# Index scores summed over heads in four column tiles, with a five-instruction opening of each threshold search

## The edit

The queries of the index are stored so that one stationary operand holds 4 heads x 32 tokens instead of 1 head x 128 tokens. The products then lie with heads and tokens together on the partitions, and one matmul of the head sum contracts over 4 heads x 32 tokens into 32 tokens. Four of them, one for each quarter of the tokens, write the partitions 0, 32, 64 and 96 of the same bank and sit in the column tiles of the array. A chunk still has 16 of them, with 128 x 32 stationary operands; they are issued when four heads are ready. The weights are rearranged once (4 copies on GpSimd, 16 small DMAs), and a block's stationary operands come from one multiplication instead of 16. The relu buffers are four instead of three. The opening of a search has five instructions instead of eleven: the maximum, the minimum of the first 256 keys alone, and three small ones. Four more score items, and the opening of block 2, go into the projection stage, whose other items are spread up to one group earlier.

```diff
-            def head_sum(k, col):
-                n, h = k // 16, k % 16
...
-                pe.matmul(ps[1][:, 0:ncol], lhsT=Dg[p % 2][:, h, :], rhs=col,
-                          start=h == 0, stop=h == 15 and not has_mask).then_inc(s_dgm, 1)
+            def quad_sums(n, c4, cols):
...
+                for q in range(4):
+                    ins = pe.matmul(ps[1][32 * q:32 * q + 32, 0:ncol], lhsT=Dg[p % 2][:, 4 * q + c4, :], rhs=cols[q],
+                                    start=c4 == 0, stop=c4 == 3 and not has_mask, tile_position=(0, 32 * q))
+                if c4 == 3:
+                    ins.then_inc(s_dgm, 1)
...
-                        h = it[1] % 16 + e
-                        ins = pe.matmul(dst[:, e * ncol:(e + 1) * ncol], lhsT=QIT[:, h // 2, TORD[p] * 128:(TORD[p] + 1) * 128],
-                                        rhs=KIT[:, h % 2, k0:k0 + ncol], start=True, stop=True)
+                        c4, q = (it[1] % 16 + e) // 4, (it[1] % 16 + e) % 4
+                        ins = pe.matmul(dst[:, e * ncol:(e + 1) * ncol], lhsT=QIT[:, c4 // 2, TORD[p], q, :],
+                                        rhs=KIT[:, c4 % 2, k0:k0 + ncol], start=True, stop=True)
...
-                    for e in range(it[2]):
-                        head_sum(it[1] + e, Rh[ORD[i] % 3][:, e * ncol:(e + 1) * ncol])
+                    c = it[1] % 16
+                    if it[2] == 4:
+                        quad_sums(n, c // 4, [Rh[ORD[i] % 4][:, q * ncol:(q + 1) * ncol] for q in range(4)])
+                    elif c % 4 == 2:
+                        quad_sums(n, c // 4, [Rh[(ORD[i] - 1 + q // 2) % 4][:, (q % 2) * ncol:(q % 2 + 1) * ncol] for q in range(4)])
...
             def bisect_open(p):
...
-                v.tensor_reduce(out=bis[:, 0:1], in_=B_[:, 0:nk], axis=AX.X, op=ALU.max)._wait_ge(s_isev, chunk_base[p + 1])
-                chain(v.tensor_tensor(out=t256, in0=B_[:, nk - 256:nk], in1=pmask[:, par * 256:(par + 1) * 256], op=ALU.add))
-                chain(v.tensor_reduce(out=bis[:, 1:2], in_=t256, axis=AX.X, op=ALU.min))
-                chain(v.tensor_reduce(out=bis[:, 2:3], in_=B_[:, 0:nk - 256], axis=AX.X, op=ALU.min))
...
+                v.tensor_reduce(out=bis[:, 0:1], in_=B_[:, 0:nk - 255], axis=AX.X, op=ALU.max)._wait_ge(s_isev, chunk_base[p + 1])
+                chain(v.tensor_reduce(out=bis[:, 1:2], in_=B_[:, 0:256], axis=AX.X, op=ALU.min))
+                chain(v.tensor_scalar(out=bis[:, 5:6], in0=bis[:, 0:1], scalar1=bis[:, 1:2], scalar2=1.0 + 2.0 ** -10,
+                                      op0=ALU.subtract, op1=ALU.mult))
+                chain(v.scalar_tensor_tensor(out=Wt, in0=pow2, scalar=bis[:, 5:6], in1=pow2e, op0=ALU.mult, op1=ALU.add))
+                chain(v.tensor_tensor(out=bis[:, 6:7], in0=bis[:, 0:1], in1=Wt[:, 0:1], op=ALU.subtract))
...
+    n_ahead = 4
+    n_tail_items += n_ahead
...
+    search_at[len(units) - 1] = [("open", 2, 0)]
```

More of the change, by code:

```diff
@@ L122, in build_program @@
     WIDX = sb([128, 9, 16], F32)
+    WR = WIDX[:, 0:8, :].rearrange("p i c -> p (i c)").rearrange("p (q x) -> p q x", q=4)
     eps_t = sb([128, 1], F32)
@@ L129, in build_program @@
     Wt = sb([128, KBIS], F32)
+    pow2e = sb([128, KBIS], F32)
     o_QT = cur[0]
@@ L136, in build_program @@
     o_QIT = cur[0]
-    QIT = sb([128, 8, 1024], BF16)
+    QIT = sb([128, 2, 8, 4, 128], BF16)
     o_QTend = cur[0]
@@ L236, in build_program @@
     Q64 = R6.sb([128, 2, 8, 2, 4], BF16)
-    zs = R6.sb([128, 8], F32)
+    I4 = R6.sb([128, 32], BF16)
+    W2 = att.rearrange("p (h x) -> p h x", h=4)
     R2 = Region()
@@ L256, in build_program @@
     R2 = Region(o_xs)
-    Dg = [R2.sb([128, 16, 128], BF16) for _ in range(2)]
+    Dg = [R2.sb([128, 16, 32], BF16) for _ in range(2)]
+    Rh.append(R2.sb([128, 1024], BF16))
     IS1 = R2.sb([128, 512], F32)
@@ L261, in build_program @@
     R2 = Region(o_rope)
-    t256 = R2.sb([128, 256], F32)
     NB1 = R2.sb([128, 512], BF16)
@@ L453, in build_program @@
     for i_ in range(n_tail_items):
-        pos_ = i_ * (4 * (len(groups) - 1 - n_tail)) // n_tail_items
+        pos_ = i_ * (4 * (len(groups) - 2 - n_tail)) // n_tail_items
         tail_at[n_tail + pos_ // 4][pos_ % 4].append(i_)
@@ L458, in build_program @@
     search_at = [[] for _ in units]
-    tail_pieces = [("open", 0)] + [("step", k_) for k_ in range(KBIS)] + [("mask", 0)]
+    search_pieces = [("open", 1, 0)] + [("step", 1, k_) for k_ in range(KBIS)] + [("mask", 1, 0)]
     first_u = groups[chunk0_group][0] + 1
-    for n_, piece_ in enumerate(tail_pieces):
-        search_at[min(len(units) - 1, first_u + n_ * (len(units) - first_u) // len(tail_pieces))].append(piece_)
+    for n_, piece_ in enumerate(search_pieces):
+        search_at[min(len(units) - 2, first_u + n_ * (len(units) - 1 - first_u) // len(search_pieces))].append(piece_)
+    search_at[len(units) - 1] = [("open", 2, 0)]
     pool_loads = [(load_groups[l - NF], 0, l) for l in range(NF, 20)]
@@ L494, in build_program @@
         d_wq = [sem("d_wq%d" % j) for j in range(2)]
+        d_wr = sem("d_wr")
         s_qmm, s_qsq, s_qsd, s_qcp, s_qd, s_qst, s_qr, s_qc, s_qtr, s_qte = [
@@ L500, in build_program @@
         d_cvo = sem("d_cvo")
-        s_ap, s_dg, s_dgv, s_qk, s_rl, s_dgm, s_cm, s_isev, s_b, s_nb, s_s, s_ex, s_pv, s_ep, s_mul, s_mix, s_tt, s_te = [
+        s_ap, s_dg, s_dgv, s_qk, s_rl, s_dgm, s_cm, s_isev, s_b, s_nb, s_s, s_ex, s_pv, s_ep, s_mul, s_mix, s_tt, s_te, s_wt = [
             sem("s_" + n) for n in ("ap", "dg", "dgv", "qk", "rl", "dgm", "cm", "isev", "b", "nb", "s", "ex", "pv",
-                                    "ep", "mul", "mix", "tt", "te")]
+                                    "ep", "mul", "mix", "tt", "te", "wt")]
         s_sp, s_ix, s_sd1, s_wb, s_ttr, s_tev, s_sdb, s_sch, s_sia, s_bp, s_bm, s_bc = [
@@ L557, in _ @@
                     sp.dma_start(out=dst, in_=src).then_inc(d_ko[js], 16)
+            sp.wait_ge(s_wt, 1)
+            for h in range(4):
+                for q in range(4):
+                    sp.dma_start(out=WR[32 * h:32 * h + 32, q, :], in_=W2[32 * q:32 * q + 32, h, :]).then_inc(d_wr, 16)
             sp.wait_ge(s_qte, NQ)
@@ L665, in _ @@
             load_q(1)
+            g.wait_ge(s_kv, 17)
+            for h in range(4):
+                ins = g.tensor_copy(out=W2[:, h, :].rearrange("p (i a e) -> p i a e", i=8, a=2),
+                                    in_=WIDX[:, 0:8, :].rearrange("p i (a h e) -> p i a h e", a=2, h=4)[:, :, :, h, :])
+            ins.then_inc(s_wt, 1)
+            g.wait_ge(s_wt, 1)
+            for h in range(4):
+                g.tensor_copy(out=I4[32 * h:32 * h + 32, :], in_=ident_b[32 * h:32 * h + 32, 32 * h:32 * h + 32]).then_inc(s_pc, 1)
+                g.wait_ge(s_pc, NPC + h + 1)
             g.wait_ge(s_xs, 17)
@@ L724, in diag @@
             def diag(p):
[L725 to L730, removed]
+                if p == 3:
+                    g.wait_ge(d_wr, 256)
+                g.wait_ge(s_dgm, chunk_base[p - 1])
+                g.tensor_tensor(out=Dg[p % 2].rearrange("p (q c) t -> p q c t", q=4),
+                                in0=I4.unsqueeze(1).unsqueeze(1).to_broadcast([128, 4, 4, 32]),
+                                in1=WR[:, :, 4 * TORD[p]:4 * TORD[p] + 4].unsqueeze(3).to_broadcast([128, 4, 4, 32]),
+                                op=ALU.mult).then_inc(s_dg, 1)
             def gate(p):
@@ L758, in _ @@
                 if p == 5:
-                    g.wait_ge(s_dgm, 16 * len(idx_chunks))
+                    g.wait_ge(s_dgm, len(idx_chunks))
                     g.wait_ge(s_nb, 2)
@@ L843, in q_transposes @@
                 ins.then_inc(s_qtr, 1)
-            def head_sum(k, col):
-                n, h = k // 16, k % 16
+            def quad_sums(n, c4, cols):
                 p, k0, ncol, has_mask = idx_chunks[n]
-                if h == 0 and n > 0:
+                if c4 == 0 and n > 0:
                     pe.wait_ge(s_isev, n)
-                if k == 16 * chunk_base[p]:
+                if c4 == 0 and n == chunk_base[p]:
                     if p <= 2:
@@ L1368, in diag @@
             def diag(p):
[L1369 to L1373, removed]
+                if p == 1:
+                    v.wait_ge(s_pc, NPC + 4)
+                    v.wait_ge(d_wr, 256)
+                v.tensor_tensor(out=Dg[p % 2].rearrange("p (q c) t -> p q c t", q=4),
+                                in0=I4.unsqueeze(1).unsqueeze(1).to_broadcast([128, 4, 4, 32]),
+                                in1=WR[:, :, 4 * TORD[p]:4 * TORD[p] + 4].unsqueeze(3).to_broadcast([128, 4, 4, 32]),
+                                op=ALU.mult).then_inc(s_dgv, 1)
@@ L1375, in bisect_open @@
             def bisect_open(p):
-                i = TORD[p]
-                nk = 256 * (i + 1)
-                par = i % 2
+                nk = 256 * (TORD[p] + 1)
                 B_ = IS[p]
```

(30 more changed lines are left out.)

## The computation

```python
def index_scores(qi, wi, ki, q_pos, k_pos):
    dots = jnp.einsum("bthd,bld->bthl", qi.astype(jnp.float32), ki.astype(jnp.float32))
    s = jnp.einsum("bth,bthl->btl", wi.astype(jnp.float32), jax.nn.relu(dots))
    return jnp.where(k_pos[None, None, :] <= q_pos[None, :, None], s, -jnp.inf)
...
        sc = index_scores(qib, wib, ki, tb, k_pos)
        _, idx = lax.top_k(sc, topk)          # topk = 256
        valid = idx <= tb[None, :, None]
        return sparse_attend(qb, take_rows(k, idx), take_rows(v, idx), valid)
```

## Where the time went without the edit

| what | us |
|---|---|
| median of 3 runs | 999.35 (999.16 to 1000.36) |
| the profiled execution, own time | 999.4 |
| its span on the slowest core | 997.6 |
| TensorE busy in 650 to 850 us (200 us) | 184.2 |
| VectorE busy in the same stretch | 190.4 |
| ScalarE busy in the same stretch | 176.9 |
| opening of the search over 1792 keys, from 747.95 to 755.24 | 7.29 |
| of it: max over 1792; add over 256; min over 256; min over 1536; seven small ones | 2.01; 1.24; 0.42; 1.75; 0.15 to 0.32 each |
| last projection matmuls (L953) before 625, last mask written from 853.55 | |
| output projection (L1122) from about 875 to the end | |

### One profiled run, no edit

How to read it: one execution, slowest core, us unless ns; L and a number is a source line. 1 busy time by engine, 2 the same in 40 slices (tenths; PEclk the granted TensorE clock), 3 DMA queues, 4 the chain that set the end, 5 groups by cost and what they waited for, 6 DMA issues and landing times.

```text
span 997.6 us, 19311 instructions; the slowest of 8 cores (989.2 to 997.6 us)
## 1 busy us (share of the span) xinstructions
PE 921.7 (92%) x6801; PEld 539.9 (54%) x6878; DVE 559.3 (56%) x1448; ACT 501.9 (50%) x922; POOL 184.4 (18%) x340
## 2 busy tenths in 40 slices
PE   5588999999999998899999999889899999699998
PEld 2355644444576666666667656333454566344444
DVE  3487856632244365634454537999999999212221
ACT  2598745522335564663100344899988887500000
POOL 2145551100001121111220020230303012300000
PEclk9799999999999998999999999999999999989999
DMA  9979159740047765967997500500000007576664
GB/s 214 305 219 251 49 95 161 133 85 1 1 78 136 121 113 87 145 96 120 155 159 113 82 1 2 85 1 1 1 1 1 2 1 127 107 158 144 143 145 110
DMA packets 27967, 98.51 MB, mean 99 GB/s; under 512 B 6489, under 2 KB 8545, under 8 KB 22113
## 3 DMA queue, kind: packets, MB, share of 16 engines
q0 software_dynamic: 9792, 59.05, 37.2%
q1 hardware_dynamic: 18082, 38.21, 13.8%
HBM read 145.49 MB, written 10.81 MB: 157 GB/s over the span
## 4 chain that ended last, share of the span: by engine, by line
PE 62%; DVE 24%; DMA 5%; ACT 4%; issue 3%; POOL 1%; ACTq 0%; SPq 0%; DVEq 0%; POOLq 0%
PE psum L953 26%; DVE t L1396 14%; PE psum L826 12%; PE psum L1122 11%; DMA t<-w_kv 3%; PE psum L803 2%; DVE t L1401 2%; DMA t<-xall 2%; PE psum L1022 1%; DVE t L1398 1%; ACT t L1558 1%; PE psum L872 1%; PE psum L855 1%; DVE t L1380 1%; DVE t L1383 1%
## 5 line engine op out<-in xcount | busy, mean ns | idle before, releaser
L953 PE MATMUL psum<-t,t 128*128 128x384 bf16 (+1 forms) x1920 | 299.9, 313 | 0.6 <-ACT t L1725 0.5
L953 PEld LDWEIGHTS psum<-t,t 128*128 128x128 bf16 x1920 | 184.9, 98 | 94.9 <-issue 3.6
L1396 DVE TENSOR_SCALAR_CACHE_REDUCE t<-t,t 128x512 bf16<-128x512 f32 (+6 forms) x98 | 151.5, 1546 | 3.3
L1684 ACT ACTIVATE t<-psum 128x1024 bf16<-128x1024 f32 x140 | 136.9, 1030 | 27.8 <-PE psum L872 27.8
L826 PE MATMUL psum<-t,t 128*128 128x512 bf16 x562 | 129.3, 379 | 0.7
L1122 PE MATMUL psum<-t,t 128*128 128x512 bf16 x500 | 111.7, 383 | 0.9 <-issue 0.2
L872 PE MATMUL psum<-t,t 128*128 128x512 bf16 (+1 forms) x290 | 80.1, 360 | 12.3 <-ACT t L1684 7.7
L1545 DVE TENSOR_TENSOR t<-psum,t 128x512 f32<-128x512 f32 (+1 forms) x36 | 22.8, 634 | 117.2 <-PE psum L1122 113.7
L826 PEld LDWEIGHTS psum<-t,t 128*128 128x128 bf16 x576 | 54.9, 98 | 59.7
L855 PE MATMUL psum<-t,t 128*128 128x512 bf16 (+1 forms) x300 | 82.4, 362 | 2.8 <-ACT t L1670 2.5
L1686 ACT ACTIVATE t<-psum 128x1024 bf16<-128x1024 f32 x72 | 73.6, 1023 | 21.1 <-PE psum L888 21.1
(11 more groups left out here) (212 smaller groups left out, 1241.8 us busy)
## 6 DMA issues: line engine op xcount, KB each, us to landing
t<-w_f POOLq DMA_DIRECT2D x20, 1024.0 KB, 10.9
t<-xall SPq DMA_DIRECT2D x17, 1024.0 KB, 16.8
t<-w_q POOLq DMA_DIRECT2D x4, 2048.0 KB, 17.7
t<-w_out POOLq DMA_DIRECT2D x4, 2048.0 KB, 16.4
t<-xall SPq DMA_DIRECT2D x32, 256.0 KB, 4.9
y_own<-t SPq DMA_DIRECT2D x32, 256.0 KB, 3.3
t<-w_kv POOLq DMA_DIRECT2D x4, 592.0 KB, 21.6
v_own<-t SPq DMA_DIRECT2D x8, 128.0 KB, 3.5
```

The source lines that it names most:

```text
L953: ins = pe.matmul(ps[bk][:, 0:nn], lhsT=Wf[l % NF][:, kt, sub * 128:(sub + 1) * 128], rhs=xnT_own[:, kt, c0:c0 + nn], start=kt == 0, stop= ...
L1396: chain(v.tensor_scalar(out=jb[:, 0:nk], in0=IS[p][:, 0:nk], scalar1=bis[:, 6:7], scalar2=None, op0=ALU.is_ge, op1=ALU.add, accum_out=bis[ ...
L1684: ac.activation(out=Rh[ORD[i] % 3], in_=PP[i % 2], func=AF.Relu)._wait_ge(s_qk, ORD[i] + 1).then_inc(s_rl, 1)
```

## Expected

With VectorE's searches shortened and TensorE relieved, ScalarE was to limit the attention stage. Of the 24 us by which the last mask comes earlier, 20 were taken: 999.35 - 20 = about 979.5 us, range 972 to 990.

## On the chip

The kernel now needs 1.1% less time.

The changed kernel took 988.56 us against 999.86 us before: a ratio of 0.9885, 95% interval 0.9864 to 0.9906. It is faster by 11.3 us.

The account below looks back on a forecast made before the run.

Parts of the forecast that it names:

- The 20 us: Whole kernel: the part of the last mask's 24 us that the prediction took as gain, from 999.35 us.
- VectorE brings the last mask 24 us earlier: End of VectorE's searches: shorter openings and block 2's earlier first halving together bring the last mask about 24 us earlier.
- The openings were priced well: VectorE, five search openings left in the attention stage: 4.1 us less at 1792 keys, about 14 us in all.
- The first halving of block 2: VectorE: starts about 10 us earlier, its opening moved into the last projection unit and the projection some 4 us shorter.
- The column tiles run side by side: TensorE head sums: four column tiles at once, a chunk falling from 4.3 to about 1.4 us.
- The 0.27 us for a head sum: TensorE: cost of one head sum before the change, taken as 59.8/223 us.
- The projection stage, 4 us shorter forecast: Projection stage: cheaper head sums free 7 us, added score items take 2 to 3 back, some 4 us shorter.
- The four added items: Projection stage: four more score items there take back 2 to 3 us.
- ScalarE leaves 20 of the 24 us: Attention stage: ScalarE then limits; its waits for TensorE, 20.8 us before exponentials, shrink but not to nothing; 20 us gained.
- ScalarE's work at 198 of the 220 us: ScalarE, 640 to 860 us: relus and exponentials 170.5 us, with evictions about 198; only four relus leave.
- freed 35 us on TensorE: Attention stage: cheaper chunks of head sums free some 35 us of TensorE.
- The rearranged weights lie under slack: Weight set-up: the rearranged weights and small DMAs lie under earlier work with slack; no cost was counted.

## Review

### Why the prediction was right in direction and too high in size

Forecast were 979.5 us (972 to 990) and faster; measured were 988.56 us, 11.3 us less than before instead of 20. The 20 us were some 4 in the projection stage and 16 in the attention stage behind it, and nothing for the query projection. The stages gained 0.7 and 12.7 us, and the query projection lost 1.7. So 3.3, 3.3 and 1.7 us are missing: the attention stage, where the forecast saw the limit, is less than half of the miss.

**The main cause.** The shorter searches took VectorE off the chain that sets the attention stage, and from there on ScalarE and TensorE, which hand two PSUM buffers to and fro, set it at about 230 us. With the five-instruction openings and the moved work alone the kernel took 991.61 us (ratio 0.9919) and with the column tiles alone 996.24 us (0.9967); with both 988.56. What the openings gain without the four moved score items was not measured; the items account for some 3 to 4 us that the attention stage lost and the projection stage took on. The attention stage, from the last projection matmul to the last attention matmul, went from 242.9 to 230.2 us; with four halvings fewer in each of its searches on top it still took 230.3 us. With half of ScalarE's relu left out as well it took 207.7 us.

**VectorE brings the last mask 24 us earlier.** Of these 24 us the shorter projection stage was to give 4. Against the last projection matmul, where 20 remain, the last mask came 18.7 us earlier. The openings were priced well: the one over 1792 keys went from 7.3 to 2.8 us, and the five of the stage together from 28.4 to between 12.5 and 13.3 us, a saving of 15 to 16 (14 forecast). The first halving of block 2 was to start 10 us earlier, the 4 included. It started 3.9 us after the last projection matmul instead of 9.3: 5.4 us, since the opening still stands behind VectorE's own last projection work. Some 2 us of these savings did not reach the last mask, and no run shows why.

**The column tiles run side by side: right.** Four head sums take 0.43 us from the end of the matmuls ahead of them to the start of those after, where two took 0.43 and four 0.86 before. A chunk of 512 keys costs 1.7 us instead of 3.4 in that measure; 4.3 and 1.4 were forecast. The 0.27 us for a head sum came from the wrong line (L872, the score matmuls); the head sums' own line, L855, gives 62.6/234, also 0.27, so that slip cost nothing. The price was too high because it divides busy time by the count: two head sums are busy for 0.59 us, yet the next matmul starts 0.43 us after the first of them. The timelines of TensorE in the projection stage, before and after (L872 and L895 are the score matmuls, L855 and L876 the head sums):

```profile
620.65 0.59 PE L872 MATMUL psum<-t,t 128*128 128x512 bf16 x2
621.08 0.59 PE L855 MATMUL psum<-t,t 128*128 128x512 bf16 x2
621.51 2.75 PE L953 MATMUL psum<-t,t 128*128 128x276 bf16 x22
```

```profile
603.97 0.59 PE L895 MATMUL psum<-t,t 128*128 128x512 bf16 x2
604.50 0.40 PE L876 MATMUL psum<-t,t 128*32 128x512 bf16 x4
604.83 1.11 PE L979 MATMUL psum<-t,t 128*128 128x276 bf16 x8
```

Before, two score matmuls take 0.43 us from start to start. After, the four sums begin 0.53 us behind the start of the two score matmuls, 0.10 us later than that, and the next matmul starts 0.33 us after them. The trace records the weight loads of the four sums at 604.50 to 604.60 us, with the sums and not ahead of them, so what fills the 0.10 us stays open. The Trainium skill, on the page "TensorE: Matmul & The Clock Gate", section "Measured speedup vs the span model", gives 2.38 times for three column tiles. The overlap agrees in this trace, and four tiles gained 2.0 times here, with the 0.10 us ahead of them counted in.

**The projection stage, 4 us shorter forecast; 0.7 measured.** With the column tiles alone it saved 3.3 us, where 7 were forecast from 0.27 us a head sum; from start to start one took 0.22. The four added items took 2.6 back, as forecast (2 to 3).

**The step that failed: ScalarE leaves 20 of the 24 us, since its waits shrink with TensorE's work.** It named the right engine, with the wrong reason. It put ScalarE's work at 198 of the 220 us from 640 to 860; the trace of before has 189.5. And it freed 35 us on TensorE and let ScalarE's waits shrink by that. TensorE's busy time in the attention stage did fall, from 219.2 to 194.6 us, but ScalarE's waits did not shrink with it. Before, ScalarE waited 20.8 us for the attention logits, 4.9 of them in one wait behind the last mask. With the shorter searches and the moved items alone it waited 15.1 us, in 41 waits, and with the column tiles on top, where TensorE was busy 18.8 us less (213.4 to 194.6), just as long (core 1, 623 to 853 us):

```profile
ACT t L1713 <- PE psum L911: 15.1, 41, 0.7
```

The head sums that became cheap belong to the score items, in which TensorE was waiting for ScalarE already. The attention items, in which ScalarE waits for TensorE, kept all of their matmuls. So the column tiles gave the attention stage only 2.1 us (232.3 to 230.2) while TensorE's waits for relu and exponential grew from 13.4 to 30.8 us. Leaving out the mask matmuls, some 31 us of the work that the exponentials wait for, did shorten the stage, by 17.4 us. From the last mask to the last attention matmul the kernel took 6 us longer than before, where the forecast gave up 4. Of the 12.7 us that the stage lost, 3 to 4 were only moved into the projection with the four items.

**The rearranged weights lie under slack: wrong, by 1.7 us.** The query projection grew from 132.1 to 133.8 us. GpSimd's eight copies stood ahead of the gathers and the first query copy in the same queue, and TensorE waited 1.5 us for the latter. With the copies moved the stage took 132.2 us.

**The sum as measured:** +1.7 query projection, -0.7 projection, -12.7 attention, +0.4 until the output projection starts, +0.1 output, -0.6 ahead of the query projection, that is 11.8 us less in the medians of the profiled executions, beside 11.3 us in the times, which go by the slowest core.

### What to carry to other kernels

When three engines are each over 85% busy in a stage, taking time from the one in the chain is worth only the distance to the next. Ask of every saved microsecond in which kind of item it lies and who waits for whom there: a matmul made cheaper where TensorE already waits buys almost nothing, one taken from where ScalarE waits buys a good part of itself. Put new set-up work behind what the queue still has to deliver, even where the engine is idle most of the time: 2.7 us of small copies cost 1.7 us of the kernel.

### What the runs showed of the hardware that was not expected

Small VectorE instructions with two tensor inputs stretch while GpSimd runs one of its own. The addition over 256 elements had a median of 0.42 us, and took 1.24 us at 749.88 in the kernel before, while GpSimd multiplied from 749.69 to 750.84:

```profile
749.69 1.15 POOL L740 TENSOR_TENSOR t<-t,t 128x512 bf16<-128x512 f32 x1 [4.99 <-ACT t L1698]
```

After the change the same happened to the 14-element instruction of block 2's opening: 0.78 us at 629.38, 0.23 us in the opening of 1792 keys, with this beside it:

```profile
629.06 1.06 POOL L748 TENSOR_TENSOR t<-t,t 128x512 bf16<-128x512 bf16 x1
```

In both cases VectorE's instruction ends behind GpSimd's (751.12 after 750.84, 630.16 after 630.12). So does the one-element instruction with two tensor inputs in a halving: 0.22 us as a rule, it took 1.05 from 747.41 us in the kernel after, with a multiplication on GpSimd from 747.39 to 748.44. The single-input minimum over 256 elements at 741.37 us kept its 0.41 us under a GpSimd instruction that ran from 740.62 to 741.66. The Trainium skill, on the page "SBUF — State Buffer", section "SBUF: two separate sides", has the two engines share a port pair that is locked for a whole instruction; the trace agrees with that in these places. No run here isolated it.

The 16 small DMAs of the weights keep the SyncE queue busy for about 10 us, at 0.59 us each (median on core 0). The trace has no wait for them.
